# Modulation products moved out of an attention, and a later release of ring slabs

## The chip, the cores and the metric

One core of one Trainium2 chip runs the whole program. The metric is the device time of one execution in microseconds (us); the median of several executions counts. The data are random, in 32-bit floating point.

## The reference

Two blocks of two layers each. The first (a recurrence and attentions with two mixtures of experts) is not touched. In the second, every layer is modulated by a vector `c`:

```python
m_l = (silu_c @ w_mod[i] + b_mod[i])[:, None, :]
sh1, sc1, g1, sh2, sc2, g2 = jnp.split(m_l, N_MOD, axis=-1)
...
x = x + g1 * ol
x = x + g2 * sq_relu_mlp(modulate(x, norm2_g[i], sh2, sc2), mlp_w1[i], mlp_w2[i])
```

`modulate(x, g, shift, scale)` is `rmsnorm(x, g) * (1 + scale) + shift`, `sq_relu_mlp(h, w1, w2)` is `square(relu(h @ w1)) @ w2`. There are 256 tokens of width 1024, `w_mod[i]` is 1024 x 6144. In layer 0 `ol` is `attention_mixer`: two attentions (16 steps each here, one of 8 heads and one tile of 128 tokens a step), called mla and gqa in the kernel, whose outputs together go through `a_w_out`.

## The kernel before

The program is written by hand for each engine: TensorE (PE), VectorE (DVE), ScalarE (ACT), GpSimd (POOL) and SyncE (SP) each have one instruction stream that runs in order, and semaphores join them. `make_plan()` is a planner that is run on the host: it walks through the whole program in order and gives each TensorE result ("unit") one of 8 PSUM banks, in rotation or from a list, and each weight slab (2 MB, 128 x 4096) one of `RING = 6` ring buffers. It also notes in `last_reader` what frees a slab. SP loads slabs in the order of the program (`load`, line 745); before slab n it waits for the last reader of slab n - 6: for a unit that is the moment at which that unit's bank is full, for a tuple a semaphore's value. SP's queue is in order, so a load that waits holds back all loads behind it.

A modulation slab is a 1024 x 512 piece of `w_mod`. VectorE multiplies its eight 128-row tiles by the eight columns of `silu(c)` and adds them up (`multiply_c`, lines 2291, 2293, 2295), which leaves one 128 x 512 partial product. Its sum over the partitions comes in one of two ways:

- `sum_up` (line 1010): one matmul with a matrix of ones gives the sum on all partitions. The first MLP uses it for `mod0.gate2` (2 slabs) and `mod1.pre1` (4 slabs), the second for `mod1.gate2` (2 slabs). The partial product is kept in a buffer of its own, and the planner's `sum_up` names the semaphore `.partial` as last reader.
- `collect` (line 1018): a matmul with a one-hot matrix puts the sums of two slabs into two of 24 rows; VectorE's `keep` (line 2280) adds them to `mod_rows`, which already holds the bias. Later `spread` (line 1027) broadcasts one of these rows to all partitions. Here the partial product lies in the slab itself, which is free once the matmul is done.

In layer 0, `mod0.gate1` (2 slabs) is collected by `mods0[0]`, `mod0.pre2` (4 slabs: two of the shift, two of the scale) by `mods0[1]` ahead of the mla attention and `mods0[2]` behind it. VectorE multiplies the last two slabs beside the steps of the mla attention, one tile a step (`multiply_scale`, the `beside` of `full_attend`).

The attentions: a step is logits (line 981), maximum on VectorE (line 2405), exponential on ScalarE (line 1817), transposes (line 988), product with the values (line 997), scaling on VectorE (lines 2413, 2415). Then the a_out stage: turn (line 930), spreads (line 1027), projections (line 945: 4 units of 16 matmul passes each, 64 in the trace), and on VectorE `modulated_after`: for each unit a multiply by the gate and an add to `h` (lines 2231, 2232), the scale (line 2239), the norm (lines 2186, 2189).

The MLP has 8 steps. Each weight slab is split into a high part (ScalarE, `mlp_high`, line 1717) and a low part (VectorE, `mlp_low`, line 2301), in halves; `MLP_PARTS` is the order of the 32 halves, and high and low parts are made four halves ahead. The first four low parts stand on VectorE inside `modulated_after`, after the first unit; the first four high parts on ScalarE ahead of the statistics of the norm. TensorE's order in step j: sum-up of that step's modulation slab if there is one (`MLP_MODS`), the hidden matmuls of step j (lines 1494 to 1496), the out matmuls of step j - 1 (lines 1475 to 1477). SP's order around the a_out stage, as the ring has it: `a_out` 0 and 1, `mlp0.w1` 0, `mod0.gate2` 0, `mlp0.w1` 1, `mlp0.w2` 0, `mod0.gate2` 1, `mlp0.w1` 2, `mlp0.w2` 1, `mod1.pre1` 0, `mlp0.w1` 3, ... Of these `mlp0.w1` 1 and `mlp0.w2` 0 take the buffers of `mod0.pre2` 2 and 3.

Of the kernel before, what the change touches and what calls it, by code (L numbers as in the profile page):

```python
# [24 lines left out]
P = 128  # L25
D = 1024
# [14 lines left out]
MODS0 = ((("mod0.gate1", 0), ("mod0.gate1", 1)), (("mod0.pre2", 0), ("mod0.pre2", 1)),  # L41
         (("mod0.pre2", 2), ("mod0.pre2", 3)))
# [87 lines left out]
class Plan:  # L130
# [56 lines left out]
    def sum_up(self, name, i, banks):  # L187
        assert len(self.units.get(name, [])) == i
        self.take(name, 1, banks)
        self.last_reader[self.slabs[name][i]] = (name + ".partial", i + 1)  # L190
# [20 lines left out]
def make_plan():  # L211
# [58 lines left out]
    p.collect("mods0", MODS0[2])  # L270
    p.take("gqa_qT", 4)
    p.take("gqa_kT", 2)
    p.heads("gqa", 16, 1)
    p.take("turn.a_out", 4)
    p.take("mod0.gate1", 2)
    p.take("mod0.pre2", 4)
    for i in range(2):
        p.stream("a_out", 1, 2)
    p.take("turn.n2_0", 4)
# [95 lines left out]
def build(nc, A, out):  # L375
# [5 lines left out]
    with ctx:  # L381
# [269 lines left out]
        def view_k(ap, k, n):  # L651
# [4 lines left out]
                   "mod1.gate2": two}  # L656
        silu_c = small[:, 464:472]
# [191 lines left out]
        def _(pool):  # L849
# [37 lines left out]
            load("rope2d_loaded", rope2d, A["rope2d"])  # L887
            gain_row(6)
# [19 lines left out]
        def _(pe):  # L908
# [539 lines left out]
            collect(U["mods0"][2], MODS0[2])  # L1448
# [8 lines left out]
            drained(pe, U["gqa.out"][15])  # L1457
            turn("turn.a_out", b2_o)
            for name, n in (("mod0.gate1", 2), ("mod0.pre2", 4)):
                for k in range(n):  # L1460
                    spread(U[name][k], name, k, U["mods0"][2])
            turned("turn.a_out")
            for i, idx in enumerate(K["a_out"]):
                slab_in(idx)
                project(U["a_out"][2 * i:2 * i + 2], idx, 512, tokens)

# [200 lines left out]
        def _(act):  # L1667
# [353 lines left out]
            turn("turn.a_out", xT3)  # L2021
            copies("mod0.gate1", gate)
            copies("mod0.pre2", shift, units=2)
            for n in range(4):
                mlp_high(0, n)
# [88 lines left out]
        def _(dve):  # L2114
# [105 lines left out]
            def modulated_after(name, gate, scale, shift, bias):  # L2220
# [5 lines left out]
                for j, u in enumerate(U[name]):  # L2226
# [6 lines left out]
                    if j == 0 and name == "a_out":  # L2233
                        for n in range(4):
                            mlp_low(0, n)
                    if j == 1:
# [4 lines left out]
                    if j >= 2:  # L2241
                        called.append(tile_ready())
                for t, call in enumerate(called):
# [153 lines left out]
            def full_attend(name, o, beside=lambda s: None):  # L2397
                for s in range(19):
                    if s < 16:
# [7 lines left out]
                        beside(s)  # L2407
                    if s >= 3:
# [7 lines left out]
                                              exp_inv[:, a % 4, 0, 0:1], None, ALU.mult), u)  # L2416

# [454 lines left out]

            def multiply_scale(s):

# [227 lines left out]
```

## Time and profile before

| | |
|---|---|
| Time, median of 3 executions | 2513.03 us (2512.52 to 2518.71) |
| The profiled execution: its time / its span | 2512.52 us / 2510.7 us |
| Busy, share of the span | PE 94%, DVE 75%, ACT 54%, POOL 1% |
| mla attention, from the first logits to the last drain | 1706.7 to 1742.9 us |
| gqa attention | 1749.1 to 1789.0 us |
| a_out stage, from the turn to the last projection | 1789.1 to 1829.1 us |
| First MLP, from the first hidden matmul to the last out matmul | 1840.0 to 2033.7 us |
| Second MLP begins | 2319.5 us |

Times within the execution count from the start of the span. PE, PEld (its weight loads), DVE, ACT and POOL are engines; SPq is SP's queue. "Busy" counts overlapping work of one engine once. A matmul in 32-bit floating point runs as several passes, so the trace counts more matmuls than the code has.

### The profile page before, as it was taken

What the parts mean: (1) busy time and instruction counts of PE and PEld (TensorE: products, weight loads), DVE (VectorE), ACT (ScalarE), POOL (GpSimd) and SP (SyncE); (2) the same over time, 40 slices, a digit from 0 to 9 for tenths busy, and PEclk for the clock granted to TensorE, in tenths of its full rate; (3) what the DMA queues carried; (4) which work ended last, traced back from release to release, by engine and by line L of the source; (5) the groups of instructions that cost most, each with busy time, mean ns of one, the idle gap of its engine ahead of it and who ended that gap; (6) DMA issues with size and microseconds to landing.
All of it is one profiled execution on the core that took longest, in us unless ns stands there. A gap on an engine that the chain in (4) does not pass through costs nothing.

```text
span 2510.7 us, 29908 instructions
## 1 busy us (share of the span) xinstructions
PE 2350.4 (94%) x11078; PEld 1729.9 (69%) x11078; DVE 1883.6 (75%) x2285; ACT 1358.4 (54%) x1495; POOL 20.5 (1%) x39
## 2 busy tenths in 40 slices
PE   7998999999997978999999998799989999988998
PEld 6556777777775456777777775456578864844987
DVE  2846999999996464999999998866466856564665
ACT  3235988888884143988888885125433312102332
POOL 0000000000000000000000001000000000000000
PEclk9998999999998988999999999899989999998999
DMA  9213988898886311999888998454046742532460
GB/s 341 101 67 149 380 355 362 368 372 357 354 355 243 134 68 67 372 368 381 358 358 357 370 377 306 148 185 168 21 168 248 270 158 101 199 136 76 161 241 17
DMA packets 115417, 603.67 MB, mean 240 GB/s; under 512 B 5208, under 2 KB 8352, under 8 KB 90556
## 3 DMA queue, kind: packets, MB, share of 16 engines
q1 hardware_dynamic: 111536, 588.83, 60.5%
q0 software_dynamic: 3792, 13.62, 1.6%
q8 instruction: 61, 1.00, 0.2%
q14 instruction: 28, 0.23, 0.0%
HBM read 601.38 MB, written 1.05 MB: 240 GB/s over the span
## 4 chain that ended last, share of the span: by engine, by line
PE 53%; DVE 21%; issue 13%; ACT 9%; DMA 2%; DVEq 1%; SPq 0%; ACTq 0%
PE bank L945 10%; DVE slab_parts L2634 8%; ACT high L1853 6%; PE bank L1246 4%; PE bank L1565 3%; PE bank L1198 3%; PE bank L1062 3%; PE bank L1225 3%; PE bank L1187 2%; PE bank L1494 2%; PE bank L1496 2%; PE bank L1495 2%; PE bank L1475 2%; PE bank L1477 2%; PE bank L1476 2%
## 5 line engine op out<-in xcount | busy, mean ns | idle before, releaser
L2634 DVE TENSOR_TENSOR slab_parts<-ring,high 128x2048 fp32r<-128x2048 f32 x384 | 862.0, 2287 | 36.7 <-ACT high L1853 32.3
L1853 ACT ACTIVATE high<-ring 128x2048 fp32r<-128x2048 f32 x384 | 728.5, 1914 | 42.4 <-PE bank L1198 34.4
L1198 PE MATMUL bank<-high,xT_parts 128*128 128x512 f32 x1024 | 293.8, 409 | 17.9 <-DVE slab_parts L2634 14.1
L1697 ACT ACTIVATE arena<-bank 128x512 f32<-128x512 f32 (+4 forms) x170 | 93.5, 585 | 400.3 <-PE bank L945 93.8
L1198 PE MATMUL bank<-slab_parts,xT_parts 128*128 128x512 f32 x1024 | 278.6, 394 | 0.0
L945 PE MATMUL bank<-ring,xT 128*128 128x512 f32 (+3 forms) x576 | 242.4, 583 | 8.6 <-DVE xT L2252 4.5
L1198 PEld LDWEIGHTS bank<-high,xT_parts 128*128 128x128 f32 x1024 | 184.0, 189 | 78.6 <-DVE slab_parts L2634 38.5
L1198 PEld LDWEIGHTS bank<-slab_parts,xT_parts 128*128 128x128 f32 x1024 | 193.4, 189 | 45.5
L1859 ACT ACTIVATE arena<-bank 64x512 f32<-64x512 f32 (+2 forms) x352 | 184.7, 534 | 64.5 <-PE bank L1225 54.4
L945 PEld LDWEIGHTS bank<-ring,xT 128*128 128x128 f32 x576 | 112.9, 198 | 136.8 <-issue 125.8
L2301 DVE TENSOR_TENSOR slab_parts<-ring,high 128x2048 fp32r<-128x2048 f32 x64 | 145.7, 2290 | 51.3 <-ACT high L1717 50.7
L1717 ACT ACTIVATE high<-ring 128x2048 fp32r<-128x2048 f32 x64 | 121.8, 1912 | 96.5 <-PE bank L1477 70.9
L1225 PE MATMUL bank<-high,hidden_parts 128*128 128x512 f32 x512 | 151.7, 418 | 7.4 <-DVE hidden_parts L2656 4.7
L1494 PE MATMUL bank<-xT_parts,high 128*128 128x256 f32 x512 | 149.9, 293 | 5.8 <-DVE slab_parts L2301 4.0
L1496 PE MATMUL bank<-xT_parts,slab_parts 128*128 128x256 f32 x512 | 145.4, 284 | 0.0
L1495 PE MATMUL bank<-xT_low,high 128*128 128x256 f32 x512 | 145.2, 284 | 0.0
L1225 PE MATMUL bank<-slab_parts,hidden_parts 128*128 128x512 f32 x512 | 142.2, 400 | 0.0
L1215 PEld LDWEIGHTS bank<-arena 128*128 128x128 f32 x1024 | 121.8, 192 | 5.9 <-ACT arena L1859 3.1
L1215 PE MATMUL bank<-arena 128*128 128x64 f32 x1024 | 123.0, 273 | 2.2 <-ACT arena L1859 2.2
L1225 PEld LDWEIGHTS bank<-high,hidden_parts 128*128 128x128 f32 x512 | 88.6, 192 | 43.1 <-DVE slab_parts L2634 21.9
L1859 ACT ACTIVATE xT_parts<-bank 128x512 fp32r<-128x512 f32 x128 | 76.3, 598 | 77.0 <-PE bank L1187 75.5
L1246 PE MATMUL bank<-arena 128*128 128x512 f32 x256 | 115.2, 592 | 2.7 <-DVE arena L2664 2.7
(373 smaller groups left out, 3525.5 us busy)
## 6 DMA issues: line engine op xcount, KB each, us to landing
ring<-in_moe_w_gate SPq DMA_DIRECT2D x64, 2048.0 KB, 8.4
ring<-in_moe_w_up SPq DMA_DIRECT2D x64, 2048.0 KB, 9.1
ring<-in_moe_w_down SPq DMA_DIRECT2D x64, 2048.0 KB, 8.9
ring<-in_mlp_w SPq DMA_DIRECT2D x32, 2048.0 KB, 12.9
ring<-in_w_mod SPq DMA_DIRECT2D x24, 2048.0 KB, 8.7
ring<-in_even_w_in SPq DMA_DIRECT2D x7, 2048.0 KB, 21.3
ring<-in_odd_w_in SPq DMA_DIRECT2D x6, 2048.0 KB, 10.4
ring<-in_h_w_in SPq DMA_DIRECT2D x6, 2048.0 KB, 8.2
```

The costliest lines, as they stand in the source:

```text
L945: last = mm(banks[u.bank][:, 0:n], lhs(k, tile), w[:, k, c0:c0 + n], start=(k == 0), stop=(k == k_tiles - 1))
L1198: last = mm(dst[:, :], seated2[:, 4 * half + k, e], part_[:, k, :], start=(half == a == k == 0), stop=(half == a == 1 and k == 3))
L1215: last = mm(dst[:, (4 * w + f) * SEATS:(4 * w + f + 1) * SEATS], raw[:, w, f * P:(f + 1) * P], fold, start=True, stop=True)
L1225: last = mm(dst[:, :], hidden2[:, f], part_[:, f, :], start=(a == f == 0), stop=(a == 1 and f == 3))
L1246: ins = mm(banks[bank][:, :], weightedT[:, (j // 2) * P:(j // 2 + 1) * P], pair_y[:, (j % 2) * 512:(j % 2 + 1) * 512], start=first, stop=last)
L1494: mm(dst, w_high[:, k, fs], xT_high[:, k, :], start=(k == 0), stop=False)
L1495: mm(dst, w_high[:, k, fs], xT_low[:, k, :], start=False, stop=False)
L1496: last = mm(dst, w_low[:, k, fs], xT_high[:, k, :], start=False, stop=(k == KD - 1))
L1853: act_fn(hi, weight_half(layer, name, half), ACT.Copy).then_inc(sem(f"high{layer}"), 1)
L1859: act_fn(dst, src(banks[u.bank]), func).then_inc(done or moe_drained[layer][u.bank], 1)
L2301: v.tensor_tensor(w_low, loaded, w_high.bitcast(F32), ALU.subtract).then_inc(sem("mlp_low"), 1)
L2634: v.tensor_tensor(low, w, hi.bitcast(F32), ALU.subtract).then_inc(sem(f"low{layer}"), 1)
```

## The change

The last two slabs of `mod0.pre2` (the scale) are no longer collected. VectorE multiplies them after the turn of the a_out stage, each is summed by `sum_up` behind the a_out projections, and the result is added to `scale`, into which POOL has loaded the bias before. `mods0[2]` is gone, so TensorE makes four spreads, and makes them ahead of the turn; ScalarE's copies change their order with them. The turn's wait is a count `gqa_o` that VectorE raises by a small copy after each step of both attentions. The four low parts of `mlp_low` stand ahead of `modulated_after`, and the scale is made after all four units. In the planner, `sum_up` now names its unit (the sum-up matmul) as last reader of the slab, for every slab that it is called for, also those of the two MLPs.

```diff
--- before.py
+++ after.py
@@ -38,8 +38,7 @@
 HGRN_STAGES = ("level64", "level32", "level16", "level8", "diagonal", "level128")
 BESIDE = ("fox_q", "fox_q", "fox_k", "fox_k", "hgrn_g", "hgrn_g")
 MLP_STEPS = 8
-MODS0 = ((("mod0.gate1", 0), ("mod0.gate1", 1)), (("mod0.pre2", 0), ("mod0.pre2", 1)),
-         (("mod0.pre2", 2), ("mod0.pre2", 3)))
+MODS0 = ((("mod0.gate1", 0), ("mod0.gate1", 1)), (("mod0.pre2", 0), ("mod0.pre2", 1)))
 MOD_ROWS = 24
 MOD_ROW = {f"mod{l}.{part}": 12 * l + r for l in range(2)
            for part, r in (("pre1", 0), ("gate1", 4), ("pre2", 6), ("gate2", 10))}
@@ -184,10 +183,10 @@
         for slab, i in slabs:
             self.last_reader[self.slabs[slab][i]] = self.units[name][-1]
 
-    def sum_up(self, name, i, banks):
-        assert len(self.units.get(name, [])) == i
+    def sum_up(self, name, i, banks=None):
+        assert len(self.units.get(name, [])) == i or banks is None
         self.take(name, 1, banks)
-        self.last_reader[self.slabs[name][i]] = (name + ".partial", i + 1)
+        self.last_reader[self.slabs[name][i]] = self.units[name][-1]
 
     def mlp(self, layer):
 
@@ -267,15 +266,16 @@
     p.take("mla_kT", 8)
     p.collect("mods0", MODS0[1])
     p.heads("mla", 16, 1)
-    p.collect("mods0", MODS0[2])
     p.take("gqa_qT", 4)
     p.take("gqa_kT", 2)
     p.heads("gqa", 16, 1)
+    p.take("mod0.gate1", 2)
+    p.take("mod0.pre2", 2)
     p.take("turn.a_out", 4)
-    p.take("mod0.gate1", 2)
-    p.take("mod0.pre2", 4)
     for i in range(2):
         p.stream("a_out", 1, 2)
+    for k in range(2, 4):
+        p.sum_up("mod0.pre2", k)
     p.take("turn.n2_0", 4)
     p.mlp(0)
     slabs = {}
@@ -654,6 +654,8 @@
         two, four = [rows[:, 512 * i:512 * (i + 1)] for i in range(2)], [at(16384 + 512 * i, 512) for i in range(4)]
         partial = {"mod0.pre1": four, "mod0.gate1": two, "mod0.gate2": two, "mod1.pre1": two + two,
                    "mod1.gate2": two}
+        for name in ("mod0.pre2",):
+            partial[name] = [view_k(slab_ap(idx), KD, 512)[:, 0] for idx in K[name]]
         silu_c = small[:, 464:472]
         mod_rows = routers[0:MOD_ROWS, 0:512]
         one_hot = w_fox_f[:, 0:2 * MOD_ROWS - 1]
@@ -885,6 +887,8 @@
             gain_row(5)
             pool.wait_ge(normed, 5)
             load("rope2d_loaded", rope2d, A["rope2d"])
+            pool.wait_ge(sem("gqa_o"), 16)
+            load("bias0_pre2", scale, A["b_mod"][0, 4 * D:5 * D].partition_broadcast(P))
             gain_row(6)
             pool.wait_ge(sem("gate_used"), 1)
             load("bias0_gate2", gate2, A["b_mod"][0, 5 * D:6 * D].partition_broadcast(P))
@@ -1445,7 +1449,6 @@
             attend("mla", 16, 1, full_logits(96, 1), 4, b2_probs,
                    lambda s: drained(pe, U["mla.logits"][s]), b2_turned,
                    lambda s: [(0, 64, [(t, ml_v[:, t, s // 2, :]) for t in range(4)])])
-            collect(U["mods0"][2], MODS0[2])
             pe.wait_ge(sem("gqa_qk"), 1)
             turn_heads("gqa_qT", 8, lambda hh, t: z_gq[:, t * 512 + hh * 64:t * 512 + (hh + 1) * 64], 64)
             turn_heads("gqa_kT", 2, lambda hh, t: z_gk[:, t * P + hh * 64:t * P + (hh + 1) * 64], 64, 4)
@@ -1454,15 +1457,18 @@
             attend("gqa", 16, 1, full_logits(64, 4), 4, b2_probs,
                    lambda s: drained(pe, U["gqa.logits"][s]), b2_turned,
                    lambda s: [(0, 64, [(t, z_gv[:, t, s // 8 * 64:(s // 8 + 1) * 64]) for t in range(4)])])
-            drained(pe, U["gqa.out"][15])
+            pe.wait_ge(sem("gqa_o"), 16)
+            for k in range(2):
+                spread(U["mod0.gate1"][k], "mod0.gate1", k, U["mods0"][1])
+            for k in range(2):
+                spread(U["mod0.pre2"][k], "mod0.pre2", k, U["mods0"][1])
             turn("turn.a_out", b2_o)
-            for name, n in (("mod0.gate1", 2), ("mod0.pre2", 4)):
-                for k in range(n):
-                    spread(U[name][k], name, k, U["mods0"][2])
             turned("turn.a_out")
             for i, idx in enumerate(K["a_out"]):
                 slab_in(idx)
                 project(U["a_out"][2 * i:2 * i + 2], idx, 512, tokens)
+            for k in range(2, 4):
+                sum_up(U["mod0.pre2"][k], "mod0.pre2", k)
 
             def out_part(layer, j, half, tile, w_high, w_low):
 
@@ -2018,9 +2024,9 @@
             copies("gqa_qT", qT2, 64)
             copies("gqa_kT", kT2, 64)
             full_attend("gqa")
-            turn("turn.a_out", xT3)
             copies("mod0.gate1", gate)
             copies("mod0.pre2", shift, units=2)
+            turn("turn.a_out", xT3)
             for n in range(4):
                 mlp_high(0, n)
             tile_stats(h, u_buf)
@@ -2230,16 +2236,19 @@
                     full(dve, u)
                     drain(v.tensor_tensor(tmp, banks[u.bank][:, :], gate[:, half], ALU.mult), u)
                     link(v.tensor_tensor(dst, dst, tmp, ALU.add))
-                    if j == 0 and name == "a_out":
-                        for n in range(4):
-                            mlp_low(0, n)
-                    if j == 1:
+                    if j == 1 and name == "hyena_out":
                         for u, cs in zip(U[bias][2:4], (slice(0, 512), slice(512, 1024))):
                             full(dve, u)
                             drain(v.scalar_tensor_tensor(scale[:, cs], banks[u.bank][:, :], 1.0, g[:, cs],
                                                          ALU.add, ALU.mult), u)
                     if j >= 2:
                         called.append(tile_ready())
+                if name == "a_out":
+                    dma_done(dve, "bias0_pre2")
+                    for u, cs in zip(U[bias][2:4], (slice(0, 512), slice(512, 1024))):
+                        full(dve, u)
+                        drain(v.tensor_tensor(scale[:, cs], scale[:, cs], banks[u.bank][:, :], ALU.add), u)
+                    link(v.scalar_tensor_tensor(scale, scale, 1.0, g, ALU.add, ALU.mult))
                 for t, call in enumerate(called):
                     norm_tile(t, call, h, u_buf, scale, shift)
                 used(g)
@@ -2394,7 +2403,7 @@
                                 link(ins)
                         drain(ins, u)
 
-            def full_attend(name, o, beside=lambda s: None):
+            def full_attend(name, o):
                 for s in range(19):
                     if s < 16:
                         u = U[name + ".logits"][s]
@@ -2404,7 +2413,6 @@
                             drained(dve, before)
                         tell(v.tensor_reduce(neg_max[:, s % 2, 0, 0:1], banks[u.bank][:, :], AX_X, ALU.max,
                                              negate=True), name + "_max")
-                        beside(s)
                     if s >= 3:
                         a = s - 3
                         u = U[name + ".out"][a]
@@ -2414,6 +2422,7 @@
                         hh, t = a // 2, a % 2
                         drain(v.tensor_scalar(o[:, t, hh * 64:(hh + 1) * 64], banks[u.bank][:, 0:64],
                                               exp_inv[:, a % 4, 0, 0:1], None, ALU.mult), u)
+                        v.tensor_copy(stat[:, 162:163], stat[:, 163:164]).then_inc(sem(name + "_o"), 1)
 
             link(v.memset(stat[:, :], 0.0))
             tell(v.memset(eps_col, EPS), "eps_ready")
@@ -2869,16 +2878,14 @@
                  "mla_qk")
             multiply_c("mod0.pre2", 1)
             keep(U["mods0"][1])
-
-            def multiply_scale(s):
-
-                multiply_c("mod0.pre2", 2 + s // 8, tiles=(s % 8, s % 8 + 1))
-
-            full_attend("mla", b2_o, multiply_scale)
-            keep(U["mods0"][2])
+            full_attend("mla", b2_o)
             tell(v.tensor_copy(stat[:, 165:166], z_gq[:, 0:1]), "gqa_qk")
             full_attend("gqa", b2_o[:, :, 512:1024])
             turn("turn.a_out", xT3)
+            for i in range(2, 4):
+                multiply_c("mod0.pre2", i, i)
+            for n in range(4):
+                mlp_low(0, n)
             modulated_after("a_out", gate, scale, shift, "mod0.pre2")
 
             def add_mod(layer, mod, i):
```

## Rows read from the trace of the kernel before

**Rows 1.** Stretches of the mla and gqa attention: busy time (x count) by engine.

```profile
core 0: us, PE busy (x) PEld busy (x) DVE busy (x) ACT busy (x) POOL busy (x), PEclk, DMA share, GB/s
1720.00:1725.00 5.00, 5.00 (x36) 3.94 (x35) 4.44 (x10) 2.86 (x7) 0.00 (x0) 1.00 0.02 6
...
1760.00:1765.00 5.00, 5.00 (x30) 3.35 (x29) 2.27 (x6) 2.57 (x7) 0.00 (x0) 1.00 0.00 0
```

**Rows 2.** Timeline, PE in the a_out stage: start, length, what.

```profile
1789.09 1.97 PE L930 MATMUL bank<-resident,arena 128*128 128x128 f32 x16 [0.63 <-DVE arena L2415]
...
1790.99 8.02 PE L1027 MATMUL bank<-routers,resident 24*128 24x512 f32 x12
...
1798.93 30.17 PE L945 MATMUL bank<-ring,xT 128*128 128x512 f32 x64
```

**Rows 3.** Timeline, ACT, DVE and PE around the end of the projections.

```profile
1796.12 7.30 ACT L1717 ACTIVATE high<-ring 128x2048 fp32r<-128x2048 f32 x4
...
1810.09 8.89 DVE L2301 TENSOR_TENSOR slab_parts<-ring,high 128x2048 fp32r<-128x2048 f32 x4
...
1829.14 0.69 DVE L2231 TENSOR_TENSOR arena<-bank,arena 128x512 f32<-128x512 f32 x1 [5.19 <-PE bank L945]
...
1833.45 1.97 PE L930 MATMUL bank<-resident,arena 128*128 128x128 f32 x8 [4.35 <-DVE arena L2189]
```

**Rows 4.** Chain of waits in the first MLP: start, length, what.

```profile
1872.87 0.37 SPq L745
1873.28 14.09 DMA ring<-in_mlp_w
1887.40 1.93 ACT high L1717
...
1897.90 0.76 DVE rows L2295
1898.68 0.37 SPq L745
```

**Rows 5.** Timeline, PE's sum-ups in the first MLP.

```profile
1876.05 1.02 PE L1010 MATMUL bank<-rows,resident 128*128 128x512 f32 x2
...
1899.37 1.02 PE L1010 MATMUL bank<-rows,resident 128*128 128x512 f32 x2
...
1924.56 1.12 PE L1010 MATMUL bank<-rows,resident 128*128 128x512 f32 x2 [1.72 <-DVE rows L2295]
...
1950.61 2.07 PE L1010 MATMUL bank<-rows,resident 128*128 128x512 f32 x2 [2.45 <-DVE rows L2295]
...
1975.65 1.02 PE L1010 MATMUL bank<-rows,resident 128*128 128x512 f32 x2
...
1998.96 1.02 PE L1010 MATMUL bank<-rows,resident 128*128 128x512 f32 x2
```

**Rows 6.** Timeline, DVE and PE between the attentions.

```profile
1742.62 0.28 DVE L2415 TENSOR_SCALAR arena<-bank,stat 128x64 f32<-128x64 f32 x1
...
1745.18 2.81 PE L970 MATMUL bank<-resident,arena 128*64 128x128 f32 x24 [1.03 <-DVE stat L2879]
```

**Rows 7.** Timeline, PE at the hyena output.

```profile
2267.19 3.70 PE L1027 MATMUL bank<-routers,resident 24*128 24x512 f32 x8
...
2274.88 15.68 PE L945 MATMUL bank<-ring,xT 128*128 128x512 f32 x32 [0.99 <-ACT xT L1697]
...
2292.40 14.00 PE L945 MATMUL bank<-ring,xT 128*128 128x512 f32 x32
```

**Rows 8.** Stretch after the spreads; PEclk is the granted clock's share of 2.4 GHz.

```profile
1795.00:1800.00 5.00, 5.00 (x7) 1.54 (x6) 0.00 (x0) 4.37 (x4) 0.00 (x0) 0.50 0.00 0
```

**Rows 9.** DMA issues at 1829.14 and at 1898.68: count, size, us to landing.

```profile
ring<-in_mlp_w SPq DMA_DIRECT2D x1, 2048.0 KB, 8.9
...
ring<-in_w_mod SPq DMA_DIRECT2D x1, 2048.0 KB, 9.1
```

**Rows 10.** Timeline, SP and PE in the second MLP.

```profile
2374.14 0.99 SPq L745 DMA_DIRECT2D ring<-in_mlp_w  x2
...
2377.34 1.02 PE L1010 MATMUL bank<-rows,resident 128*128 128x512 f32 x2
```

## Prediction

> **What bounds the kernel now.** I read the page first: TensorE has work nearly all the time, so time is lost or won only where it waits. Then I read the stages that the diff touches, from the end of the first attention (1742 us) to the end of the first MLP (2035 us), in the timeline, the stretches and the chain of waits.
>
> Both attentions run TensorE without a gap: in a 5 us stretch of the first it is busy 5.00 us although VectorE is busy 4.44 us, and in the second, with VectorE at 2.27 us, it is again 5.00 us [rows 1]. The products that VectorE makes beside the first attention are thus covered by TensorE's own work; TensorE never waits for them there.
>
> The a_out stage is a run of TensorE too: turn, six spreads, 64 projection matmuls, 1789.09 to 1829.1 [rows 2]. VectorE does its part inside that run: the four low parts of the MLP's first weights (8.89 us) lie under the projections, and when the last projection is done only one multiply-add and one norm stand before the next turn at 1833.45 [rows 3].
>
> The first MLP is not bound by TensorE but by a loop through the ring. The chain of waits shows it: VectorE finishes a partial product and SP, released by it, issues a modulation slab at 1872.87 and behind it the next w1 slab, that lands 14.1 us later. ScalarE makes its high half, VectorE the low half, then squares, a second low half and the next partial product, which ends at 1898.65 and releases SP again [rows 4]. One turn is 1898.68 - 1872.87 = 25.8 us. TensorE's own work for it is 1998.96 - 1975.65 = 23.3 us, so it waits 1.72 and 2.45 us at its sum-up (line 1010) in two turns [rows 5].
>
> **The change, part by part.**
>
> *Products and collect leave the first attention.* The 16 vector products beside it cost TensorE nothing, so taking them away gives nothing (bounds: 0, and the rival below). The third collect, its keep and a copy stand between VectorE's last drain, which ends at 1742.90, and the turn at 1745.18. Without collect and keep the turn follows a marker and a copy, at about 1743.3: 1.9 us won (1.7 to 2.1) [rows 6].
>
> *The marker copies*, 32 of one column, lie where VectorE idles more than half of the time [rows 1]; only the last one counts, +0.1 us (0 to 0.3).
>
> *Spreads first, then turn; four instead of six.* The trace of before holds the same order at the hyena output: four spreads, 16 transposes, an exposed drain, projections: 7.7 us until the first projection, 15.6 us for the first 32 matmuls, 14.0 us for the other 32 [rows 7]: 37.3 us. Before it is 1829.1 - 1789.09 = 40.0 us. So -2.7 us. In both places the granted clock falls to half (1.2 GHz) for some microseconds after the spreads [rows 8]. Bounds: 0 if the clock stays low longer; -5.6 if it does not fall at all (64 matmuls at the 14.0 us per 32, 3.7 for spreads, 2.0 for the turn, 1 for the drain: 34.4).
>
> *Products of the scale after the turn.* Beside the first attention they fill 4.44 - 2.27 = 2.17 of each 5 us, over its 36 us 15.6 us [rows 1]; with two low parts (4.4) 20 us, under some 30 us of projections [rows 2]. Nothing; without that cover, 15.6.
>
> *The freed slab is late.* This is the main step. Slabs 1 and 2 of the ring (mod0.pre2, 2 and 3) were free when the third collect was done, and the second w1 slab came in during the second attention. Now they are freed by the sum-up matmuls that stand behind all a_out projections on TensorE. SP's queue is in order, so four loads (w1 of step 1, w2 of step 0, gate2's second, w1 of step 2) wait for it. On ScalarE the third high half waits for that landing, with the statistics of the norm queued behind it. On VectorE the third and fourth low parts wait, and behind them stands everything of the residual: the four multiply-adds, the scale and the norm. On TensorE the turn, and the MLP, wait for the norm. From the end of the last projection:
> sum-up 0.9 (two passes, less the part under the last projection); landing of a w1 slab 8.9 [rows 9]; ScalarE's high half 1.9, then two low parts of 2.2, with the second high half under the first of them, 6.4 (from 7.30 for four highs and 8.89 for four lows); three more multiply-adds of two steps of 0.69 and their gaps, 3 x 1.45 = 4.35; the scale, two adds of the same size and one product of twice the size, 2.8; then the last multiply-add and the norm as before, 4.35 [rows 3]. Together 27.7 us; before, 1829.1 to 1833.45, it was 4.35 alone. So +23.3 us. ScalarE's statistics end under the scale products. Bounds: half a microsecond less in the gaps; 9.1 for the landing and 2.07 for the sum-up if the clock is low: +22.8 to +25.
>
> The landing measured here is 8.9 us [rows 9]. The Trainium skill, "DMA: Bandwidth & Descriptors", section "Anatomy of one DMA", puts a transfer at about 2.0 us plus its bytes over 436 GB/s; for this slab that is an estimate of 6.8 us, and the sum would be 2.1 us lower. The row is of the same slab size and queue, so it stands.
>
> *All modulation slabs of the MLP are now freed by the sum-up, not by the partial product.* The edit of the planner's sum_up changes last_reader for every slab that passes it: gate2, pre1 and, in the second MLP, gate2. This puts TensorE's queue into the loop above. Turn by turn: first, SP was released at 1872.87; the sum-up starts at 1876.05 behind the out matmuls and ends 1877.1: +4.2 us. That delays w1 of step 3, the low half, and the next partial product, to 1902.9. TensorE reached its sum-up at 1899.37, so it now idles 3.5 us there. In the next three turns the sum-up is released by the partial product and itself releases SP, so each adds its own time: 1.1 us at full clock, 2.1 us at half. After 1.72 us of idling it took 1.12 us, after 2.45 us it took 2.07 us [rows 5]; with turns of about 28 us against 25.0 of TensorE's work (a turn with the clock low, 1950.61 to 1975.65) the idling is near 3 us, so I take 2.1. Three times: +6.3. At the last sum-ups TensorE's own work takes over (0.26 us were slack), so 4.2 + 6.3 - 0.3 = +10.2 us (bounds 7.2 with a full clock, 12 with another slow stretch at the sixth).
>
> *Second MLP.* The release moves from 2374.14 to 2378.4, and the slab behind it lands near 2387.3 instead of 2383. TensorE began a step of some 23 us at 2377.34 and takes that slab in the next one, near 2400 [rows 10]. With high and low half (4.2 us) that leaves 9 us of cover; nothing (4 if there were none).
>
> *The bias load* on POOL's queue waits for the second attention's last marker, about 1787, and is needed 60 us later. The gain row behind it is needed at the end of the MLP. Nothing.
>
> **Sum:** -1.9 + 0.1 - 2.7 + 23.3 + 10.2 = +29.0 us. Against the profiled execution's own 2512.52 us: 2541.5 us. The median of before, 2513.03, is 0.5 us above that execution. The lower bounds together give +22, the upper +36: 2534 to 2548.
>
> **Rivals.**
> A. *VectorE did set the pace of the first attention.* Then its 15.6 us of products would come back in full: 2526. Against it: TensorE is busy 5.00 of 5.00 us with and without the products [rows 1].
> B. *The late slab alone.* The loop of the MLP is not lengthened, since the late release finds slack that I don't see: 2531. For it: only 3 of the turns show TensorE waiting. Against it: SP's row follows the partial product at once, and the wait it ends is the chain's [rows 4].
> C. *The four loads share the engines.* SP now issues four at once. If they ran side by side, the first would land with the last: at 5 us for each slab behind (9.1 for a first, 14.1 for a second) about 24 us instead of 8.9: +15, 2557. Against it is just this: of loads queued together the first landed after 9.1 us, the second 5 us later [rows 4, 9].
> D. *No slower: the MLP takes the delay back.* Its place is the same loop. If the 14 us landings there were set by the queue being behind, and not by late releases, a later start would find the slabs loaded, and the start's 23 us would be won back in the waits of the MLP; what is left is -4.5, 2508.0, not slower. It decides if the queue never idles there and ScalarE's waits for slabs together exceed the delay. Against it: the issue itself comes with the release (1872.87, 1898.68) and not before [rows 4], so a late start moves every issue along.
>
> **Numbers.** The forecast 0.70 (2541.5, own range 2534 to 2548), A 0.07, B 0.10, C 0.06, D 0.05, and 0.02 for a gain from elsewhere. The range takes in B, reaches down to A's edge and part of the way to C: 2527 to 2551; A, C, D and the gain, 0.20, stay outside. 0.3% is 7.5 us, about what a measurement of this kernel tells from no change. D is the one case inside it: same 0.05; faster 0.02; slower 0.93.
>
> **What will show it.** In the profile after: the attentions' steps unchanged; the second w1 slab issued right behind the last projection, and the third high half of ScalarE ended by a DMA; a TensorE gap near 27 us ahead of the first MLP where there were 4.4; SP in the MLP released by TensorE's sum-up line and no longer by VectorE's product; turns of 27 to 28 us instead of 25.8. Wrong it would be if the slab's wait had cover on VectorE, if the clock fell less, or if the MLP's turns stayed at 25.8.

## The result: 2.6% slower, and 39 us above the forecast

| | |
|---|---|
| Time after, median of 4 executions | 2580.26 us (2572.39 to 2583.16) |
| Time before, measured beside it | 2514.01 us |
| Ratio | 1.0255, 95% interval 1.0229 to 1.0282 |
| The profiled execution after: its time / its span | 2584.59 us / 2582.6 us |
| Forecast | 2541.5 us, range 2527 to 2551 |

The sign was right, the size was not: the time lies outside the range. The stages show where. Each is read from TensorE's timeline, from the start of its first matmul to the start of the next stage's (in us; in all the kernels of the experiments the same way).

| stage | before | after | difference | forecast |
|---|---|---|---|---|
| all ahead of the mla attention's first logits | 1706.67 | 1713.72 | +7.05 | 0 |
| mla, to gqa's transposes | 38.51 | 36.44 | -2.1 | -1.8 |
| gqa, its transposes and 16 steps | 43.91 | 76.10 | **+32.2** | 0 |
| a_out stage, to the last projection's end | 40.01 | 41.23 | +1.2 | -2.7 |
| gap, to the first hidden matmul | 10.88 | 34.31 | +23.4 | +23.3 |
| first MLP, to its last out matmul | 193.7 | 202.3 | +8.6 | +10.2 |

The stages that the forecast priced came out within some 2 us, a_out within 4. The stage that the change seemed not to touch took 32 us more; with the 3.9 us of a_out that is 36 of the 39 us above the forecast. The 7.05 us ahead of the mla attention are not put down to the change: in the kernels of the experiments, whose code is the same up to that point, it started anywhere from 1706.8 us (early_slab) to 1716.2 us (mlp_release). From the first hidden matmul of the second MLP to the end of the span it is 191.2 us before and 191.3 us after.

The page of after, its share rows and TensorE's clock in 40 slices:

```profile
PE 2391.0 (93%) x11074; PEld 1756.7 (68%) x11074; DVE 1889.7 (73%) x2317; ACT 1358.5 (53%) x1495; POOL 21.1 (1%) x40
...
PEclk9988999999998978999999999896779999998999
```

TensorE's busy time has risen by 40.6 us (before 2350.4) with four matmuls fewer, and three slices of the clock row stand at 6, 7 and 7. The longer gap is waiting and can't raise the busy time; the same work was done more slowly, at a lower clock. The stretches show how much, in gqa and behind it:

```profile
1720.00:1725.00 5.00, 5.00 (x34) 3.82 (x33) 3.01 (x10) 2.53 (x6) 0.00 (x0) 1.00 1.05 389
...
1760.00:1765.00 5.00, 5.00 (x15) 3.02 (x14) 1.29 (x4) 1.27 (x3) 0.00 (x0) 0.50 0.01 3
1795.00:1800.00 5.00, 5.00 (x18) 3.38 (x17) 1.29 (x4) 1.62 (x5) 0.00 (x0) 0.50 0.00 0
```

The row at 1760 answers to that of [rows 1]: PE busy is 5.00 of 5.00 us in both, but 15 matmuls instead of 30, and PEclk 0.50 (1.2 GHz) instead of 1.00. The busy column alone would call the two alike. The fall itself, in TensorE's timeline of after around the start of gqa:

```profile
1747.26 2.08 PE L1001 MATMUL bank<-arena 128*128 128x64 f32 x16
1750.16 2.81 PE L974 MATMUL bank<-resident,arena 128*64 128x128 f32 x24 [0.82 <-DVE stat L2882]
1754.08 3.35 PE L985 MATMUL bank<-arena,xT 64*128 64x512 f32 x6 [1.11 <-ACT arena L1703]
1757.36 1.11 PE L992 MATMUL bank<-resident,arena 128*128 128x128 f32 x4
...
1763.05 2.07 PE L985 MATMUL bank<-arena,xT 64*128 64x512 f32 x2
1765.06 1.11 PE L992 MATMUL bank<-resident,arena 128*128 128x128 f32 x4
1765.96 1.81 PE L1001 MATMUL bank<-arena 128*128 128x64 f32 x8
1767.70 2.07 PE L985 MATMUL bank<-arena,xT 64*128 64x512 f32 x2
```

and its stretches of 2 us:

```profile
1754.00:1756.00 2.00, 1.92 (x5) 0.99 (x6) 0.69 (x1) 0.00 (x0) 0.00 (x0) 1.00 0.00 0
1756.00:1758.00 2.00, 2.00 (x6) 0.70 (x5) 1.17 (x2) 1.56 (x4) 0.00 (x0) 0.55 0.00 0
```

The idle time ahead of the transposes is 0.82 us, less than the 1.03 of before [rows 6]. The 1.11 us ahead of the first logits ("<-ACT") stand in the kernels with a fast gqa too. The clock falls behind the start of the first logits. From there a step takes 1767.70 - 1763.05 = 4.65 us; before, steps started 2.48 us apart. It stays at 0.50 through the spreads and the turn and comes back in the projections, in the stretch 1840 to 1842.

The late slab came as forecast. The chain of waits of after in the gap:

```profile
1867.49 0.87 PE bank L1014 x2
1868.38 9.07 DMA ring<-in_mlp_w
1877.47 1.92 ACT high L1723
1879.42 1.84 DVE slab_parts L2310
...
1881.62 2.28 DVE slab_parts L2310
...
1889.76 0.70 DVE arena L2250
...
1891.21 1.23 DVE arena L2251
...
1898.04 1.98 PE bank L934 x8
```

The sum-up releases SP, and then landing (9.07), high half, two low parts, multiply-adds, scale (lines 2250, 2251), norm and turn follow one another with TensorE idle. Before, this gap was the 4.35 us of [rows 3].

In the first MLP the chain answers to [rows 4]:

```profile
1938.83 0.37 SPq L747
1939.24 14.16 DMA ring<-in_mlp_w
1953.43 1.92 ACT high L1723
...
1963.93 0.76 DVE rows L2304
...
1964.74 2.09 PE bank L1014 x2
1966.84 0.37 SPq L747
...
1993.00 1.14 PE bank L1014 x2
1994.15 0.37 SPq L747
```

SP (line 747) now stands behind the sum-up (line 1014), not behind the product (line 2304). Turns: 1966.84 - 1938.83 = 28.0 and 1994.15 - 1966.84 = 27.3 us, for 25.8 before.

### The profile page after: what moved, and what is told of

Its sections match the earlier page's. It is cut to its first block, busy times and chain, and to the rows that moved or that the text cites. A ratio compares the mean times of both kernels' runs of the same rounds, so it can differ in the third digit from the quotient of the medians.

```text
span 2582.6 us, 29917 instructions
## 1 busy us (share of the span) xinstructions
PE 2391.0 (93%) x11074; PEld 1756.7 (68%) x11074; DVE 1889.7 (73%) x2317; ACT 1358.5 (53%) x1495; POOL 21.1 (1%) x40
## 4 chain that ended last, share of the span: by engine, by line
PE 53%; DVE 20%; issue 13%; ACT 9%; DMA 3%; DVEq 1%; SPq 0%; ACTq 0%
PE bank L949 11%; DVE slab_parts L2643 8%; ACT high L1859 5%; PE bank L1250 4%; PE bank L1571 3%; PE bank L1202 3%; PE bank L1066 3%; PE bank L1229 3%; DMA ring<-in_mlp_w 2%; PE bank L1191 2%; PE bank L985 2%; PE bank L1500 2%; PE bank L1502 2%; PE bank L1501 2%; PE bank L1001 2%
```

## The experiments

Stages as in the table above, in us; "gqa" is the whole stage with its transposes, and in late_collect and late_collect_busy also the collect that now ends it. wait_one and wait_eight rest on two executions each, the others on four to twelve.

| kernel | time, median | ratio to before (95%) | gqa | a_out | gap | MLP |
|---|---|---|---|---|---|---|
| after | 2580.26 | 1.0255 (1.0229 to 1.0282) | 76.1 | 41.2 | 34.3 | 202.3 |
| busy_gap | 2541.26 | 1.0126 (1.0100 to 1.0152) | 44.0 | 37.6 | 33.8 | 201.2 |
| late_collect | 2541.30 | 1.0112 (1.0089 to 1.0136) | 78.3 | 38.3 | 10.9 | 192.6 |
| mlp_release | 2568.96 | 1.0215 (1.0190 to 1.0241) | 76.2 | 41.2 | 33.9 | 192.4 |
| early_slab | 2558.64 | 1.0186 (1.0166 to 1.0206) | 76.2 | 41.1 | 13.6 | 203.3 |
| three_undone | 2513.98 | 1.0006 (0.9993 to 1.0019) | 44.0 | 37.6 | 13.6 | 192.5 |
| scale_inside | 2511.61 | 1.0002 (0.9987 to 1.0017) | 44.0 | 39.3 | 10.9 | 191.9 |
| burst_inside | 2554.57 | 1.0162 (1.0135 to 1.0190) | 52.3 | 40.4 | 34.0 | 201.9 |
| half_filler | 2579.23 | 1.0247 (1.0215 to 1.0279) | 76.1 | 41.2 | 34.0 | 203.0 |
| late_collect_busy | 2511.20 | 1.0002 (0.9985 to 1.0019) | 45.0 | 36.7 | 10.9 | 192.4 |
| wait_gap | 2547.49 | 1.0126 (1.0097 to 1.0156) | 45.1 | 39.1 | 34.1 | 201.9 |
| wait_one | 2579.63 | 1.0256 (1.0194 to 1.0318) | 76.6 | 39.6 | 33.9 | 201.9 |
| wait_eight | 2545.65 | 1.0121 (1.0061 to 1.0181) | 46.3 | 39.3 | 34.2 | 202.6 |

**busy_gap** puts TensorE work where the collect had been: two matmuls (four passes), whose result nothing uses.

```diff
+            claim(U["gqa_qT"][0])
+            for _ in range(2):
+                mm(banks[U["gqa_qT"][0].bank][0:MOD_ROWS, :], one_hot[:, 0:MOD_ROWS], resident[:, 0:512], start=True, stop=True)
             pe.wait_ge(sem("gqa_qk"), 1)
```

> The changed kernel with four matmul passes (24 columns of weights, 512 columns each, the size of the removed collect, result unused) put back between the two attentions. Theory 1 (the collect's work kept the clock up: without it the granted clock falls between the attentions and the second attention is too light to bring it back): the second attention runs its steps in 2.5 us again at a granted clock of 1.00, and the time falls from 2580 by about 35 us to 2545. Theory 2 (the marker copies or the reordering slow the second attention's steps): steps stay at 4.65 us, time about 2581.

The attention ran at full clock, 44.0 us, and the time fell by 39.0 us, to 2541.26. TensorE's timeline of this kernel:

```profile
1742.56 1.90 PE L1454 MATMUL bank<-resident,w_fox_f 128*24 128x512 f32 x4
1744.39 2.81 PE L974 MATMUL bank<-resident,arena 128*64 128x128 f32 x24
1748.31 2.81 PE L985 MATMUL bank<-arena,xT 64*128 64x512 f32 x6 [1.11 <-ACT arena L1706]
1751.15 0.63 PE L992 MATMUL bank<-resident,arena 128*128 128x128 f32 x4
```

About half of the work lies in the wait for VectorE's last drain; the rest makes the stage ahead of gqa 0.9 us longer (37.4 for 36.4). The six logits matmuls take 2.81 us instead of 3.35. gqa gives 32.1 of the 39 us, the a_out stage, entered at full clock, 3.6.

**late_collect** does one part alone: the kernel of before with its third collect and `keep` behind gqa instead of ahead of it.

```diff
-            collect(U["mods0"][2], MODS0[2])
             pe.wait_ge(sem("gqa_qk"), 1)
...
                    lambda s: [(0, 64, [(t, z_gv[:, t, s // 8 * 64:(s // 8 + 1) * 64]) for t in range(4)])])
+            collect(U["mods0"][2], MODS0[2])
             drained(pe, U["gqa.out"][15])
```

> The kernel before with one thing moved: the third collect and its keep stand behind the second attention instead of between the two. No markers, no late products, no late slab. Theory 1: the gap between the attentions holds the transposes alone, the clock falls to 0.50 and the second attention costs about 36 us more: 2514 - 1.9 + 36 = 2548. Theory 2 (markers or the rest of the change are the cause): the second attention stays at 2.48 us a step, 2513.

28 us slower than before, though nothing of the late slab, the scale or the MLP is changed. gqa, whose first logits begin at 1751.03, took 78.3 us:

```profile
1752.00:1754.00 2.00, 2.00 (x5) 0.53 (x3) 1.38 (x2) 0.96 (x3) 0.00 (x0) 0.77 0.00 0
1754.00:1756.00 2.00, 2.00 (x6) 1.21 (x6) 0.69 (x1) 1.02 (x3) 0.00 (x0) 0.50 0.00 0
```

So taking the collect out of this one place is enough, and nothing else of the change is needed for the slow attention.

**mlp_release** undoes the planner's edit for the MLPs' slabs, and **early_slab** undoes it for the two slabs of the scale, with their partial products in buffers outside the slabs.

```diff
-        self.last_reader[self.slabs[name][i]] = self.units[name][-1]
+        self.last_reader[self.slabs[name][i]] = self.units[name][-1] if banks is None else (name + ".partial", i + 1)
```

```diff
-        for name in ("mod0.pre2",):
-            partial[name] = [view_k(slab_ap(idx), KD, 512)[:, 0] for idx in K[name]]
+        partial["mod0.pre2"] = two + two
```

(early_slab has the second edit and the first with `is not None`.)

> The changed kernel with the planner naming the partial product again for the slabs of the two MLPs; mod0.pre2's two late slabs are still freed by their sum-up. Prediction's step: the first MLP takes 8.9 us less than in the changed kernel (202.6 back to 193.7 us from first to last matmul), time about 2571. If the late release has nothing to do with it, the MLP stays at 202.6 and the time at 2580.

> The changed kernel with the two late partial products of mod0.pre2 written to buffers of their own, so that the partial product and not the sum-up frees the slab; the MLPs' slabs are still freed by their sum-ups. Prediction's step: the slab then lands under the a_out projections, and the gap from the last projection to the MLP's first matmul falls from 34.3 us by some 18 (the landing 8.9, the sum-up 0.9 and the highs and lows 6.4 are gone; residual and scale stay behind the low parts only in order, not in time, so up to 23 could go): 2557 to 2562. If the wait was for something else, 2580.

mlp_release took the MLP from 202.3 back to 192.4 us. In its first MLP SP waits for the product again (total us, times, longest us):

```profile
SPq L747 <- DVE rows L2304: 160.1, 8, 22.2
```

A turn there is 1988.22 - 1962.59 = 25.6 us. early_slab took the gap from 34.3 to 13.6 us and the median down by 21.6. What is left over the 10.9 of before is the scale, behind the last multiply-add in VectorE's timeline:

```profile
1861.32 0.69 DVE L2237 TENSOR_TENSOR h<-h,arena 128x512 f32<-128x512 f32 x1
...
1862.13 1.41 DVE L2249 TENSOR_TENSOR arena<-arena,bank 128x512 f32<-128x512 f32 x2
1863.57 1.23 DVE L2250 SCALAR_TENSOR_TENSOR arena<-arena,gain 128x1024 f32<-128x1024 f32 x1
```

**three_undone** joins the three repairs: the filler of busy_gap, every slab released by its partial product, and the scale's products in buffers outside the slabs. **scale_inside** is three_undone, with the sum-ups between the two a_out slabs and the scale made after the second unit. Of its edit against three_undone this is TensorE's part; the planner and `modulated_after` follow it:

```diff
             for i, idx in enumerate(K["a_out"]):
                 slab_in(idx)
                 project(U["a_out"][2 * i:2 * i + 2], idx, 512, tokens)
-            for k in range(2, 4):
-                sum_up(U["mod0.pre2"][k], "mod0.pre2", k)
+                if i == 0:
+                    for k in range(2, 4):
+                        sum_up(U["mod0.pre2"][k], "mod0.pre2", k)
```

> The changed kernel with the three things that cost it undone at once: the filler passes between the attentions, the products in buffers of their own, and every modulation slab freed by its partial product. The three separate runs saved 39, 22 and 11 us of 2580. If the three costs are separate, the sum of the stages is 2513 - 1.1 (attentions) - 2.4 (a_out stage) + 2.7 (gap, the scale still behind the last unit) = 2512, the same as before; if they overlap, 2518 or more.

> As three_undone, with the two sum-ups between the two a_out slabs on TensorE and the scale made on VectorE after the second unit, so that nothing of it stands behind the last projection. The gap to the MLP should be 10.9 us again as before, and the time 2509 to 2510, 3 to 4 us under the kernel before; if the moved sum-ups only move the cost into the projections (1.8 us) it is 2511.

With the three undone the kernel is as fast as before, within 0.2% (12 executions). Clock, slab release in the gap and slab release in the MLP are thus the whole of the loss; the rest of the change (products, spreads, markers, order of copies), taken together, is worth nothing that can be told. scale_inside brings the gap to 10.9 us, but its two sum-ups lie among the projections (39.3 for 37.6), and the time is the same.

**burst_inside** leaves after's gap as it is and adds four matmuls (eight passes, overwritten by the logits) ahead of gqa's fifth step.

```diff
                             claim(u)
+                            if name == "gqa" and s == 4:
+                                for _ in range(4):
+                                    mm(banks[u.bank][:, :], ident, resident[:, 0:512], start=True, stop=True)
```

> The changed kernel with nothing put back between the attentions, but eight full matmul passes (128 x 128 weights, 512 columns, result unused) ahead of the logits of the second attention's fifth step. Theory 1 (the attention's steps keep whichever clock they find): the clock is 0.50 up to the burst, rises in it or just behind it, and the remaining 11 steps run in 2.5 us: 2580 - 11 x 2.17 + 6 for the burst = 2562. If instead the attention itself forces the clock down, it falls again after the burst: 2586.

TensorE's timeline of this kernel around the burst:

```profile
1755.61 2.07 PE L988 MATMUL bank<-arena,xT 64*128 64x512 f32 x2
...
1760.12 5.34 PE L986 MATMUL bank<-resident 128*128 128x512 f32 x8
1765.39 1.12 PE L988 MATMUL bank<-arena,xT 64*128 64x512 f32 x2
```

Steps of 4.65 us before it, of 2.48 us (1765.39, 1767.87, 1770.35) from it to the end of gqa. So once under way, the attention's own steps neither bring the clock down nor bring it back; they keep the level that they find. The time fell by 26 us, 7 more than expected.

**half_filler** halves busy_gap's filler to one matmul (two passes):

```diff
-            for _ in range(2):
+            for _ in range(1):
```

> As busy_gap with two passes instead of four between the attentions (0.9 us of work, under the wait of 0.8 us that is there anyway). If a little work is enough the time is 2540 as in busy_gap; if it takes as much as the collect had, 2580; a mixture over the executions would show that it lies at the edge.

```profile
1749.33 1.04 PE L1454 MATMUL bank<-resident,w_fox_f 128*24 128x512 f32 x2
1750.30 2.81 PE L974 MATMUL bank<-resident,arena 128*64 128x128 f32 x24
1754.22 3.38 PE L985 MATMUL bank<-arena,xT 64*128 64x512 f32 x6 [1.11 <-ACT arena L1706]
```

TensorE has no idle time at all between the mla attention, the filler and the transposes, and the clock still falls (0.58 in the stretch 1756 to 1758) and stays. Idle time ahead of the transposes is thus not what brings it down.

**late_collect_busy** is late_collect with busy_gap's filler.

> The kernel late_collect (the kernel before, with the third collect behind the second attention) with the four filler passes between the attentions. Nothing else of the change is in it. Theory: the clock holds, the second attention takes 44 us from its transposes to its end instead of 78, and the time is that of the kernel before, 2513 (two more microseconds for the collect in its new place). If the late collect itself were the cost, 2541.

gqa 45.0 us, with the collect at its end, and the time that of before: the filler repairs late_collect in full.

**wait_gap** puts no work on TensorE but makes it wait longer: three idle copies on VectorE ahead of the signal for gqa's transposes.

```diff
             full_attend("mla", b2_o)
+            for _ in range(3):
+                link(v.tensor_copy(rows[:, 0:512], resident[:, 0:512]))
             tell(v.tensor_copy(stat[:, 165:166], z_gq[:, 0:1]), "gqa_qk")
```

> The changed kernel with three idle copies on VectorE (512 columns each) ahead of its signal that lets the second attention's transposes start, so that the gap between the attentions is as long as it was with the collect, but without work on TensorE. If it is TensorE's work in the gap that counts, the clock falls as in the changed kernel: 2580 plus the 1.5 us of the copies, 2581. If the moment at which the second attention starts counts (the old distance between the two), the clock holds: 2546.

gqa took 45.1 us: a longer wait prevents the slow attention too. This overthrew what I held till then, that gqa needs a certain amount of TensorE work in the gap. Timeline and stretches of this kernel:

```profile
1749.67 4.09 PE L974 MATMUL bank<-resident,arena 128*64 128x128 f32 x24 [2.21 <-DVE stat L2884]
1754.67 2.81 PE L985 MATMUL bank<-arena,xT 64*128 64x512 f32 x6 [0.91 <-ACT arena L1703]
```

```profile
1750.00:1752.00 2.00, 2.00 (x16) 1.86 (x15) 0.00 (x0) 1.55 (x3) 0.00 (x0) 0.75 0.00 0
1752.00:1754.00 2.00, 1.76 (x9) 1.09 (x7) 0.00 (x0) 1.38 (x3) 0.00 (x0) 0.50 0.00 0
1754.00:1756.00 2.00, 1.33 (x3) 0.67 (x4) 0.13 (x1) 0.39 (x1) 0.00 (x0) 0.90 0.00 0
...
1754.20:1754.40 0.20, 0.00 (x0) 0.00 (x0) 0.00 (x0) 0.19 (x1) 0.00 (x0) 0.50 0.00 0
1754.40:1754.60 0.20, 0.00 (x0) 0.00 (x0) 0.00 (x0) 0.00 (x0) 0.00 (x0) 0.95 0.00 0
```

The clock did fall, but inside the transposes (4.09 us for 2.81). It was back at about 1754.4 us, in the 0.91 us in which TensorE waits for ScalarE ahead of the first logits (1754.67). So the six logits matmuls found full clock, and took 2.81 us; they did not bring it back. The attention then held 1.00.

**wait_one** and **wait_eight** have one and eight such copies.

> The kernel after with one idle VectorE copy of 512 columns ahead of the signal for the second attention's transposes, where the wait of three copies held the clock. The idle ahead of the transposes should be about 1.3 us (0.8 after, 2.2 with three copies). Theory that the fall must come before the first logits: the fall moves with the idle only a little, still lands behind the first logits, so the attention stays at 0.50 from its first step, its 16 steps take 76 us and the time is near 2580. Rival, that any change of the idle shifts it: the attention takes 44 to 45 us and the time is near 2547.

> The same with eight idle copies: idle of about 4.5 us ahead of the transposes. Theory that a fall ahead of the six logits matmuls is made good by them: the clock falls at or before the transposes, is back at 1.00 within the first steps, the attention takes 44 to 47 us, and the time is near 2550 (2547 and 2.3 us more waiting). Rival, that only the one length of three copies hit a favourable moment: the attention stays at 0.50, 76 us, and the time is near 2583.

With one copy (1.28 us idle) the fall comes in the stretch 1756 to 1758, behind the first logits at 1755.57, and gqa takes 76.6 us. With eight (4.51 us idle) the clock is low from the idle time on and back at about 1756.2 us, again with TensorE idle and ahead of the first logits, at 1756.74:

```profile
1750.00:1752.00 2.00, 1.46 (x7) 1.22 (x8) 0.45 (x2) 0.36 (x1) 0.00 (x0) 0.50 0.00 0
...
1756.00:1756.20 0.20, 0.00 (x0) 0.00 (x0) 0.00 (x0) 0.20 (x1) 0.00 (x0) 0.56 0.00 0
1756.20:1756.40 0.20, 0.00 (x0) 0.00 (x0) 0.00 (x0) 0.20 (x1) 0.00 (x0) 1.00 0.00 0
```

Both times came as the theory that had replaced the first one expects. But its step that the six logits matmuls make the fall good is not what the trace shows: the clock was back before they began, and for that step the right time was luck. gqa is 30 us shorter behind a wait of 4.51 us than behind one of 1.28 us.

**What the runs settle.** In the six profiles of a slow gqa (after, late_collect, mlp_release, early_slab, half_filler, wait_one) the clock is at 0.50 in it, and in each of the six the fall comes after the first logits have begun (in mlp_release and early_slab, not shown above, they begin at 1756.56 and 1747.15, and the first stretch below 1.00 is 1758 to 1760 and 1748 to 1750). In wait_gap and wait_eight it comes earlier and is undone before they begin; in before, busy_gap, late_collect_busy, three_undone and scale_inside there is none. So in every profile the clock that gqa has behind its first logits is the one that it keeps, unless the burst changes it. Nor is the level a matter of the single execution: those of one kernel spread over 18 us at most, and a slow gqa costs some 30. Why 0.9 us more of filler (1.90 for 1.04 us) prevents the fall altogether is open: half_filler and busy_gap differ in nothing else that the profile shows, and no run here varies the filler's width or its place apart from its length. What sets the moment of the fall, and what brings the clock back while TensorE idles in wait_gap and wait_eight, is open too. The runs change work and waiting ahead of gqa, and with them always its start, so that a rival by which only the moment counts is not ruled out.

## Why the prediction was wrong, point by point

- **The step that failed** is the sentence "the attentions' steps unchanged", and under it the one on products and collect: the third collect was priced at its 1.9 us of time alone. It was also TensorE's last work ahead of gqa. Without it the granted clock fell to half behind the first logits and stayed there: +32.2 us in gqa, shown by late_collect (the removal alone costs 28 us) and busy_gap (TensorE work in its place wins 39.0 us back). That it was the collect's work and not just the time it took is not shown: wait_gap, which only waits longer, has a fast gqa as well. I had read the clock of [rows 8] and used it for the spreads and the sum-ups, but not asked what the change does to it in the longest run of light matmuls, where [rows 1] gave the price: with PE busy 5.00 of 5.00 us there is no slack, so each us of gqa at 1.00 is nearly two at 0.50.
- **The spread order** was forecast at 37.3 us. busy_gap, which enters the stage at full clock, took 37.6; after took 41.2, since it came in at 0.50 and made its spreads (7.19 us for busy_gap's 5.30) and the start of the projections so. Its term was right and its premise fell with the step above: 3.6 of the 39 us. The lower bound adds up to 34.7 us (28.0, 3.7, 2.0 and 1), not 34.4, and the 37.3 leaves out the 1.8 us between the two halves of the hyena projections [rows 7].
- **The collect's own time**: -2.1 us for -1.9 and +0.1. Right. Products off the first attention: nothing won, as forecast; TensorE is busy 5.00 of 5.00 us with VectorE at 3.01. The products were sized too high: 4.44 - 3.01 = 1.43 us of each 5, an estimate of some 10 us over the attention for the 15.6 taken from the other attention's row. Rival A is out.
- **The freed slab**: +23.4 for +23.3, and early_slab gave 20.7 of it back. Its last 2.7 us are the scale, priced at 2.8. Rival C is out: the first of the queued loads landed after 9.07 us, not 24. The Trainium skill's rule ("DMA: Bandwidth & Descriptors", "Anatomy of one DMA") is a fit on transfers that GpSimd issues; SP issues these. By it the estimate of 6.8 us would have missed by 2.3 us; the measurement decides.
- **The MLP**: +8.6 for +10.2. The chain is as forecast (28.0 and 27.3 us a turn); the term was oversized by one sum-up that ran at full clock (1.14 us, I had 2.1) and by landings of 12.8 to 13.4 us in later turns for 14.1. mlp_release gave 9.9 back, so rival B is out. It also has the late start without the late releases, and its MLP is only 1.3 us shorter than before's 193.7: the MLP does not take the 23 us back, and rival D is out.
- **Second MLP, bias load, markers.** The second MLP with all behind it takes 191.3 us for 191.2: nothing, as forecast. gqa of busy_gap, with the marker copies in it, takes 44.0 us for 43.9. (Only the copies of gqa raise `gqa_o`; those of mla raise a count that nothing waits for.) The bias load was not tried by itself. That busy_gap stands at 2541.26 against the forecast's 2541.5 is in part luck: from mla to the first MLP its stages give +27.0 us for +29.0, and the stretches around them move by some us from profile to profile.
- **Range and chances.** The forecast's bounds on the clock were drawn for the a_out stage and the sum-ups alone. No rival had a stage at the other clock, though [rows 8] showed in this very kernel that it falls in work without a gap: the last idle time before that fall was the 0.63 us ahead of the turn [rows 2]. The 0.98 that I gave to the cases of the list held one kind of cost only, waits.

## What to carry to other kernels

Before a small piece of TensorE work is taken out or moved, ask what runs behind it: if that is a long, gapless run of light matmuls, read the granted clock there and price the stage at both levels, since PE busy reads 5.00 of 5.00 at either. A slab's last reader is part of the schedule of loads: moving it from a product to a matmul at the end of a queue cost 21 us once (what early_slab gave back) and 1.5 to 2.2 us in a turn of the loop. And a repair can be small: the four passes cost 0.9 us and won 39.

## What the runs showed of the hardware

- The granted clock has two stable levels in the same instruction stream: gqa's steps (two logits passes 64x512, four transposes, eight value passes of 64 columns) ran at 1.00 (2.48 us a step) or, from behind the first logits on, at 0.50 (4.65 us a step), in both cases without idle time between the steps. In burst_inside 5.34 us of eight 128x512 passes lifted it for the rest of gqa.
- The clock can come back while TensorE is idle: in wait_gap and wait_eight it did so 0.3 and 0.5 us ahead of the first logits. The Trainium skill ("TensorE: Matmul & The Clock Gate", "HAM oscillation — how this bites in real kernels") describes how a long wait between bursts makes the work behind it start at half speed. wait_eight agrees: its transposes, behind 4.51 us of idling, ran at 0.50 and took 5.33 us for 2.81. The slow gqa of after, wait_one and half_filler came another way: their waits ahead of the transposes were 0.82 and 1.28 us and none, the transposes still ran at 1.00, and the fall came later, in work.
- A load queued first of four landed as if alone (9.07 us).
